# First scale and shift rows by a selector matmul, first transposes on ScalarE's queue, gate-matrix units in the v, f and q chunks

### Which function is being tuned?

```python
mod = silu(c) @ w_ada + b_ada                    # w_ada: 1024 x 3072
shift, scale, gate = split(mod, 3)
h = rmsnorm(x, norm_g) * (1 + scale) + shift
u, v, ga, q, f, i, gb = split(h @ w_in)          # w_in: 1024 x 3584, seven of 512 columns
a_out = u * (Wm @ layernorm(v) + b_sp) * silu(ga)        # chunks of 128 rows
o, S  = hgrn2(silu(q), f, i, S0)                         # gated recurrence, 4 heads of 128
b_out = rmsnorm(o) * silu(gb)
x = x + gate * (concat(a_out, b_out) @ w_out)    # w_out: 1024 x 1024
modf = silu(c) @ w_ada_f + b_ada_f               # w_ada_f: 1024 x 2048
y = rmsnorm(x, g_final) * (1 + scale_f) + shift_f
```

### What does the change do?

Six parts. The first sequence's scale and shift rows are spread over 128 partitions by four f32 matmuls with a selector matrix (a row of ones for sequence 0), copied out of PSUM by ScalarE; the write to DRAM stays, for later sequences. The four transposes of group 0 are issued from ScalarE's queue instead of SyncE's, and SyncE issues three more staging loads before the rows of group 0 and the rest right after them. Iteration 0 takes the "late" order, so that group 1 is modulated near its end. In iteration 1 the twelve modf units stand in the v, f, q and first two gb chunks, their casts move with them, and the gate row is written and read back after the first four units. The first four slices of `w_out` are loaded as soon as their buffers are free, and multiplied before the last four.

```diff
@@ pe_prologue
+        for c, R, v in ((2, GR6, 3), (3, GR6, 3), (0, SHR, 5), (1, SHR, 5)):
+            b = take(pe, ("sel", c), s_gb0, (3, 4, 1, 2)[c])
+            pe.wait_ge(s_gsh.sem, v)
+            mm(b[:, 0:512], SEL, R[:, c % 2, :], True).then_inc(s_sel.sem, 1)
@@ pe_iter
         for t in range(4):
             pe_v(pe, g, t)
+            if t % 2:
+                pe_modf(pe, it, t // 2)
         for h in range(4):
             pe_fm(pe, g, "f", h, OF, s_f, (s_th, s_th.at(g, h)))
             if h:
                 pe_ds(pe, p, h - 1)
+            pe_modf(pe, it, 2 + h)
         for h in range(4):
             pe_fm(pe, g, "q", h, OQ, s_q, (s_qs, s_qs.at(g, h)))
             pe_ds(pe, p, 3 + h)
-            pe_modf(pe, it, h)
+            pe_modf(pe, it, 6 + h)
         for h in range(4):
             pe_fm(pe, g, "gb", h, OGB, s_gb, (s_sgb, s_sgb.at(g, h)))
...
-            pe_modf(pe, it, 4 + h)
+            if h < 2:
+                pe_modf(pe, it, 10 + h)
         for h in range(4):
             pe_fm(pe, g, "ga", h, OGA, s_ga, (s_sg, s_sg.at(g, h)))
-            pe_modf(pe, it, 8 + h)
@@ act_prologue
-        act.wait_ge(d_scr.sem, 32)
-        act.dma_start(out=GB[:], in_=modscr[0:1, 3, :].partition_broadcast(128)).then_inc(d_gb.sem, 16)
-        act.dma_start(out=SHB[:], in_=modscr[0:1, 4, :].partition_broadcast(128)).then_inc(d_gb.sem, 16)
+        for c in (2, 3, 0, 1):
+            dst = (GB if c > 1 else SHB)[:, c % 2 * 512:c % 2 * 512 + 512]
+            nc.scalar.activation(dst, bank_of["sel", c][:, 0:512], AF.Copy)._wait_ge(s_sel.sem, (3, 4, 1, 2)[c]).then_inc(s_gb0.sem, 1)
+        for t in range(4):
+            act.wait_ge(s_h.sem, s_h.at(0, t))
+            act.dma_start_transpose(out=HT[:, :, t * 128:(t + 1) * 128], in_=hx(t)).then_inc(d_ht[t].sem, 16)
@@ act_iter, pool_iter (dve_iter alike)
-        late = it % 4 == 1 and it > 1
+        late = it == 0 or it % 4 == 1 and it > 1
@@ dve_iter
         for t in range(4):
             dve_bn(dve, g, t)
+            if t == 1:
+                dve_cast_f(dve, it, 0)
         dve_nb(dve, g)
-        dve_cast_w(dve, it, 2)
+        for i in (2, 3, 4):
+            dve_cast_w(dve, it, i)
...
+        dve_cast_f(dve, it, 2)
         for n in range(4):
             dve_st(dve, p, n)
...
+            if n == 0:
+                dve_cast_f(dve, it, 4)
+                dve_modr(dve, it, 0)
+            if n == 1:
+                dve_cast_f(dve, it, 6)
-        dve_cast_f(dve, it, 0)
+        dve_cast_f(dve, it, 8)
...
+            dve_modr(dve, it, 1)
             dve_h(dve, g + 1, 0)
-            dve_cast_f(dve, it, 2)
+            dve_cast_f(dve, it, 10)
...
         dve_rn(dve, p, 1)
+        for k in range(4):
+            dve_wout(dve, 0 if it == 1 else -1, k)
...
-        for k in range(8):
+        for k in range(4, 8):
             dve_wout(dve, 0 if it == 1 else -1, k)
@@ sp_program
-        for n in range(2, 5):
+        for n in range(2, 8):
             sp_stage(sp, n)
         for t in range(4):
             sp_xn(sp, 0, t)
-        for n in range(5, 13):
+        for n in range(8, 20):
             sp_stage(sp, n)
-        sp_ht(sp, 0)
         for t in range(3):
             sp_xn(sp, 1, t)
-        for n in range(13, 20):
-            sp_stage(sp, n)
-        sp_xn(sp, 1, 3)
         for n in range(20, 24):
             sp_stage(sp, n)
...
+        sp_xn(sp, 1, 3)
         sp_ht(sp, 1)
         sp_kt(sp, 0)
         for t in range(3):
             sp_xn(sp, 2, t)
         for n in range(24, 30):
             sp_stage(sp, n)
+        sp.wait_ge(s_modr.sem, 2)
+        sp.dma_start(out=modscr[:, 0, :], in_=MODR[:, 0:1024]).then_inc(d_scr.sem, 16)
+        for n in (30, 31):
+            sp_stage(sp, n)
+        sp.wait_ge(d_scr.sem, 48)
+        sp_gate(sp, 0)
+        for n in (32, 33):
+            sp_stage(sp, n)
         sp_xn(sp, 2, 3)
-        for n in range(30, 34):
-            sp_stage(sp, n)
         for n in (32, 33):
             sp.wait_ge(cast_of(n)[0].sem, cast_of(n)[1])
+        for k in range(4):
+            sp_wout(sp, 0, k)
         sp.wait_ge(s_modr.sem, 4)
-        sp.dma_start(out=modscr[:, 0, :], in_=MODR[:, 0:1024]).then_inc(d_scr.sem, 16)
...
         sp.wait_ge(d_scr.sem, 80)
-        sp_gate(sp, 0)
-        for k in range(8):
+        for k in range(4, 8):
             sp_wout(sp, 0, k)
```

More of the change, by code:

```diff
@@ L73, in build @@
     w_adaf = din("w_adaf", [D, 2 * D]); b_adaf = din("b_adaf", [1, 2 * D])
-    par1, par2, par3 = din("par1", [128, 64]), din("par2", [128, 1088]), din("par3", [2, 1280])
+    par1, par2, par3 = din("par1", [128, 192]), din("par2", [128, 1088]), din("par3", [2, 1280])
     modscr = nc.dram_tensor("modscr", [6, 5, D], F32, kind="Internal").ap()
@@ L106, in build @@
     BM = sb("BM", [128, 512], BF16); BMS = sb("BMS", [128, 64], BF16); NHALF = sb("NHALF", [128, 4])
-    PAR = sb("PAR", [128, 64]); SC = sb("SC", [128, 8, 6], BF16)
+    PAR = sb("PAR", [128, 192]); SC = sb("SC", [128, 8, 6], BF16)
     CT = PAR[:, 0:48].rearrange("p (k b) -> p k b", b=6); LBL = PAR[:, 48:56].rearrange("p (a h) -> p a h", a=2)
-    LNVG, GN = PAR[:, 56:60], PAR[:, 60:64]
+    LNVG, GN, SEL = PAR[:, 56:60], PAR[:, 60:64], PAR[0:6, 64:192]
     LBT = sb("LBT", [128, 4]); C0 = sb("C0", [128, 4]); C1 = sb("C1", [128, 4]); NC1 = sb("NC1", [128, 4])
@@ L177, in build @@
         ("d_gate", "d_gf", "d_shf", "d_spo", "d_smp", "d_lg", "d_vso", "d_sso", "d_ys", "d_xs"))
-    s_set, s_bm = sig("s_set"), sig("s_bm")
+    s_set, s_bm, s_sel, s_gb0 = sig("s_set"), sig("s_bm"), sig("s_sel"), sig("s_gb0")
     s_cst, s_lb, s_row, s_cg = sig("s_cst"), sig("s_lb"), sig("s_row"), sig("s_cg")
@@ L584, in act_prologue @@
         act.dma_start(out=modscr[:, 4, :].rearrange("b (j c) -> b j c", j=2), in_=SHR).then_inc(d_scr.sem, 16)
-        act.wait_ge(d_scr.sem, 32)
-        act.dma_start(out=GB[:], in_=modscr[0:1, 3, :].partition_broadcast(128)).then_inc(d_gb.sem, 16)
-        act.dma_start(out=SHB[:], in_=modscr[0:1, 4, :].partition_broadcast(128)).then_inc(d_gb.sem, 16)
+        for c in (2, 3, 0, 1):
[4 more added lines that the diff above has]
+            act.dma_start_transpose(out=HT[:, :, t * 128:(t + 1) * 128], in_=hx(t)).then_inc(d_ht[t].sem, 16)
     def act_cast_f(act, it, u):
-        if it != 1:
+        if it != 1 or u < 0:
             return
@@ L741, in act_iter @@
             act_sq2(act, q, t)
-        late = it % 4 == 1 and it > 1
+        late = it == 0 or it % 4 == 1 and it > 1
+        act_cast_f(act, it, 1)
         act_f(act, g, 0)
@@ L747, in act_iter @@
                 act_sq(act, g + 1, h - 1)
+            act_cast_f(act, it, 2 * h + 1 if h < 3 else -1)
             act_f(act, g, h)
-        act_cast_f(act, it, 1)
+        act_cast_f(act, it, 7)
         for h in range(4):
@@ L752, in act_iter @@
             if h == 1:
-                act_cast_f(act, it, 3)
-        act_cast_f(act, it, 5)
+                act_cast_f(act, it, 9)
+        act_cast_f(act, it, 11)
         for h in range(4):
             act_gb(act, g, h)
-            if h == 1:
-                act_cast_f(act, it, 7)
-        act_cast_f(act, it, 9)
         act_ga(act, g, 0)
@@ L763, in act_iter @@
         act_ga(act, g, 1)
-        act_cast_f(act, it, 11)
         if late:
@@ L949, in dve_xm @@
         if t == 0 and GR[g].smp:
-            dve.wait_ge(d_gb.sem, 32 * NSEQ + 64)
-        elif t == 0:
-            dve.wait_ge(d_gb.sem, 32 * (g // 4 + 1))
+            dve.wait_ge(d_gb.sem, 32 * (NSEQ - 1) + 64)
+        elif t == 0 and g == 0:
+            dve.wait_ge(s_gb0.sem, 4)
+        elif t == 0 and g > 3:
+            dve.wait_ge(d_gb.sem, 32 * (g // 4))
         v = xu(g, t)[:TS]
@@ L1135, in dve_iter @@
             dve_bn(dve, g, t)
+            if t == 1:
+                dve_cast_f(dve, it, 0)
         dve_nb(dve, g)
-        dve_cast_w(dve, it, 2)
-        late = sq >= 0
+        for i in (2, 3, 4):
+            dve_cast_w(dve, it, i)
+        late = it == 0 or sq >= 0
         if late:
@@ L1156, in dve_iter @@
             dve_st(dve, p, 4)
+            dve_modr(dve, it, 1)
             dve_h(dve, g + 1, 0)
-            dve_cast_f(dve, it, 2)
+            dve_cast_f(dve, it, 10)
             dve_st(dve, p, 5)
             dve_xm(dve, g + 1, 1)
-            dve_cast_w(dve, it, 3)
             dve_st(dve, p, 6)
             dve_h(dve, g + 1, 1)
-            dve_cast_f(dve, it, 4)
-            dve_modr(dve, it, 0)
             dve_st(dve, p, 7)
@@ L1169, in dve_iter @@
         dve_att(dve, p, 0)
-        dve_cast_f(dve, it, 6)
         dve_fin(dve, q, 0)
         dve_att(dve, p, 1)
+        dve_modr(dve, it, 2)
         dve_fin(dve, q, 1)
         dve_att(dve, p, 2)
-        dve_cast_f(dve, it, 8)
-        dve_cast_w(dve, it, 4)
+        dve_fin(dve, q, 2)
         dve_att(dve, p, 3)
-        dve_modr(dve, it, 1)
-        dve_fin(dve, q, 2)
-        dve_cast_f(dve, it, 10)
         dve_fin(dve, q, 3)
@@ L1184, in dve_iter @@
```

(5 more changed lines are left out.)

### Where does the old version spend its time?

One profiled execution on the slowest core, in us unless ns is written; L12 is line 12 of the kernel. 1 busy time (PEld: TensorE's weight loads), 2 busy tenths in 40 slices (PEclk: granted clock), 3 DMA queues, 4 the chain that ended last, 5 costly groups with the idle time before them and its releaser, 6 DMA issues.

```text
span 1462.7 us, 21478 instructions; the slowest of 8 cores (1452.9 to 1462.7 us)
## 1 busy us (share of the span) xinstructions
PE 1243.2 (85%) x6786; PEld 572.2 (39%) x6786; DVE 1061.4 (73%) x1527; ACT 695.5 (48%) x1193; POOL 760.1 (52%) x565
## 2 busy tenths in 40 slices
PE   2486785989998998999898989998989998998631
PEld 0232232444444443444444444444444444444310
DVE  1545557696869688978788888969697979676524
ACT  3043443555554555455555355555554554644422
POOL 0126303465656565647465565646565756555522
PEclk9698987999999999999999999999999999998665
DMA  9794557334333555262515643534236453331362
GB/s 290 217 286 122 174 187 226 84 131 108 130 87 136 132 200 120 83 147 85 155 47 128 211 152 80 144 101 127 77 137 173 159 130 130 62 115 31 106 171 78
DMA packets 157729, 199.63 MB, mean 136 GB/s; under 512 B 107306, under 2 KB 111402, under 8 KB 156596
## 3 DMA queue, kind: packets, MB, share of 16 engines
q1 hardware_dynamic: 157308, 197.16, 46.4%
q10 hardware_dynamic: 312, 1.10, 0.2%
HBM read 137.35 MB, written 35.45 MB: 118 GB/s over the span
## 4 chain that ended last, share of the span: by engine, by line
PE 52%; DVE 21%; DMA 9%; issue 9%; POOL 5%; ACT 2%; SPq 1%; DVEq 0%; ACTq 0%; POOLq 0%
PE bank L271 52%; DVE XU L954 5%; DVE X L1006 3%; DMA WOG<-w_ada 2%; POOL X L1324 2%; DVE E L1082 2%; DVE ST L1048 1%; DVE SG L1056 1%; DVE KI L1068 1%; DVE MIXB L1100 1%; DMA X<-w_in 1%; DVE KT L1099 1%; POOL RSTD L1295 1%; DVE ATT L1017 1%; DVE XU L962 1%
## 5 line engine op out<-in xcount | busy, mean ns | idle before, releaser
L271 PE MATMUL bank<-HT,Win 128*128 128x512 bf16 (+1 forms) x2720 | 624.9, 381 | 35.4 <-DVE SG L1056 11.1
L271 PEld LDWEIGHTS bank<-HT,Win 128*128 128x128 bf16 x2720 | 249.2, 101 | 324.0 <-issue 72.4
L271 PE MATMUL bank<-Win,HT 128*128 128x512 bf16 (+1 forms) x1040 | 251.9, 398 | 19.2 <-DMA HT<-XU 16.2
L1343 POOL TENSOR_TENSOR SBF<-ST,DEC 128x512 bf16<-128x512 f32 x124 | 183.0, 1478 | 61.3 <-DVE ST L1048 55.2
L1324 POOL TENSOR_TENSOR X<-X,SHF 128x1024 f32<-128x1024 f32 x64 | 165.9, 2602 | 77.8 <-DVE X L1006 77.8
L1048 DVE SCALAR_TENSOR_TENSOR ST<-ST,DEC,bank 128x128 f32<-128x128 f32 x496 | 138.7, 340 | 72.0 <-PE bank L271 69.8
L1364 POOL TENSOR_TENSOR MIXA<-SG,KI 128x512 bf16<-128x512 f32 (+1 forms) x68 | 104.3, 1537 | 135.3 <-DVE KI L1068 135.3
L271 PEld LDWEIGHTS bank<-Win,HT 128*128 128x128 bf16 (+1 forms) x1040 | 104.8, 102 | 145.6 <-issue 43.1
L271 PE MATMUL bank<-WOG,MIXA 128*128 128x512 bf16 x512 | 129.7, 392 | 20.7 <-DVE WOG L996 15.6
L1375 POOL TENSOR_TENSOR KI<-TH,EI 128x512 bf16<-128x512 f32 (+1 forms) x68 | 92.0, 1353 | 89.7 <-ACT EI L702 85.5
L954 DVE SCALAR_TENSOR_TENSOR XU<-XU,RSTD,GB 128x1024 f32<-128x1024 f32 x64 | 112.6, 1759 | 20.6 <-POOL RSTD L1295 14.7
(11 more groups left out here) (142 smaller groups left out, 1596.9 us busy)
## 6 DMA issues: line engine op xcount, KB each, us to landing
X<-xp SPq DMA_DIRECT2D x64, 512.0 KB, 7.1
yp<-X SPq DMA_DIRECT2D x64, 512.0 KB, 2.7
XU<-xp SPq DMA_DIRECT2D x63, 512.0 KB, 5.8
XU<-w_out SPq DMA_DIRECT2D x24, 512.0 KB, 4.4
X<-w_ada SPq DMA_DIRECT2D x8, 1024.0 KB, 8.4
X<-w_adaf SPq DMA_DIRECT2D x8, 1024.0 KB, 6.9
X<-w_in SPq DMA_DIRECT2D x6, 1024.0 KB, 14.6
WOG<-w_in SPq DMA_DIRECT2D x5, 1024.0 KB, 15.8
```

What stands on the lines that cost most here:

```text
L271: return nc.tensor.matmul(out, lhsT, rhs, start=start, stop=True, skip_group_check=True)
L1343: nc.gpsimd.tensor_tensor(SBF[:, n, :, :], S[:], dec.unsqueeze(2).broadcast_to([128, 4, 128]), ALU.mult).then_inc(s_sbf.sem, 1)
```

### What were the times without the change?

| what | us |
|---|---|
| median of 3 runs | 1467.02 (1464.7 to 1577.45) |
| profiled execution, own time | 1464.38 |
| its span on the slowest core (core 1) | 1462.7 |
| spans of all cores | 1452.9 to 1462.7 |
| TensorE busy | 1243.2 (85% of the span) |
| VectorE busy | 1061.4 (73%) |
| GpSimd busy | 760.1 (52%) |
| ScalarE busy | 695.5 (48%) |

### What was predicted before the run?

The prediction took the first 260 us to be bound by latency, a chain of loads, casts and small matmuls in in-order engines. Its terms, 6 + 6 + 20 = 32 us gained, gave 1435 us, range 1421 to 1452.

### Did it help?

About level: a run takes 0.44% more time than it did.

The changed kernel takes 1472.37 us (median of 8 runs, lowest 1469.94) against 1467.75 us for the kernel before (median of 8, lowest 1462.89): a ratio of 1.0044, 95% interval 1.0027 to 1.0061. It is slower by some 6 us, clear of the noise but within 2%, where 32 us less were forecast. All ratios here leave out the runs in which the cores of a die had a lower clock and took longer; a median over all runs includes them. The profiled execution took 1472.31 us, its span on the slowest core (now core 4) 1470.7 us.

A forecast was written before the change was run, and what follows sets the result against it.

The forecast's parts named there:

- 6 us for rows that no longer go through DRAM: Prologue: 10.5 us of DRAM write and broadcast replaced by f32 matmuls and PSUM copies of about 4.5 us; 6 us gained.
- 6 us for weights that come earlier: Front: staging loads leave the queue behind the transposes, shrinking a 16.95 us wait; 6 us net of group 1's late modulation.
- 20 us in iteration 1: Iteration 1, 123 us against an ordinary 79: of 44 us excess, 18 to 22 gained from unit waits and the tail.
- The change acts up to 260 us alone: Whole kernel: only the first 260 us change; ordinary iterations keep work and order, so later ones give no gain back.
- Modulating group 1 late costs part of the gain: End of iteration 0: group 1's transposes wait for its late modulation; already counted in the net 6 us for earlier weights.
- the tail: Iteration 1, about 22 us before the output projection: late output weights and gate; nearly vanishes with the gate after four units.
- ten unit loads: Iteration 1: ten loads of about 7 us through two buffers need some 42 us, against about 30 us of other work.
- The strongest way to no gain: Late modulation of group 1 holds its transposes and unit loads; TensorE stalls in v and f chunks; about 1470 us.

### Why was the prediction wrong?

The main cause of the measured slowdown: moving the weight loads ahead put them beside the first transposes. With nothing else changed, holding six loads back until these transposes had landed brought their time to landing from 11.8 to 3.1 us (median of the four on the slowest core; on the others from 6.9 to 11.5 without the hold), the first f matmul from 88.0 to 78.7 us, the output projection of the first group from 252.4 to 244.8 us (244.3 before the change), and the ratio to the kernel before from 1.0044 (1.0027 to 1.0061) to 0.9973 (0.9913 to 1.0032). The two intervals overlap a little; the first f matmuls of the eight cores do not (83.9 to 92.7 us, with the loads held 78.1 to 79.7).

That explains why the kernel became slower, and not the whole miss: with the loads held it is not told apart from the kernel before, where 32 us less were forecast. The forecast added 6 us for rows that no longer go through DRAM, 6 us for weights that come earlier, and 20 us in iteration 1. Two of the three terms failed. The weights' term came out as a loss, and the largest, iteration 1, at 1 to 3 us (3.0 in the changed kernel, 2.1 alone, 1.2 with the loads held): over the eight cores the change lost 11.1 us up to the end of iteration 0 and won back 3.0 us from there to the output projection.

Step by step (`KT` is the transpose that is issued at the end of iteration 0):

- *The change acts up to 260 us alone, and the rest follows at its own pace.* Right: the output projection of group 0 began 8.1 us later on the mean of the cores, and the spans grew by 7.7 us.
- *10.5 us of way through DRAM are replaced by 4.5 us of selector matmuls and copies: 6 us gained.* Wrong in size: the 4.5 us were worked out from no row, and the selector's matmuls alone take TensorE 6.6 us (50.44 to 57.0). They also stand ahead of the small constant matmuls, whose copies VectorE makes before the first modulation; in the old way those ran while the DMA was under way. From the sums on VectorE to the first modulation core 4 needed 15.3 us before (43.86 to 59.13) and 15.3 us after (47.77 to 63.05). With the way through DRAM put back into the new order of loads, the first modulation came 0.9 to 1.7 us later: that is the gain, not 6 us.
- *Staging loads no longer stand behind the transposes in the queue, and weights come earlier: 6 us more.* This is the step that failed first and made the kernel slower. The 6 us were not worked out; they left the transposes at their old length and took moving the loads as free. The wait of 16.95 us for a load of input weights did leave the chain, but 15.61 us for the transposes took its place: loads and transposes were under way together, and this end of the chain lost about 8.5 us (first f matmul 13.4 us later, first modulation 4.9 us later). The 4.9 us too come from the new order of loads, by the trace, though no run shows it by itself: the rows of group 0 are loaded behind three more weight stages, so ScalarE squares them from 34.74 instead of 25.36 us, and the casts behind the squares, which feed the scale and shift sums, are late.
- *Modulating group 1 late costs part of the gain.* Not borne out. With the loads held, putting iteration 0 back into the ordinary order, and the loads of group 1's rows ahead of six weight loads, moved its end (`KT`) from 143.9 to 146.3 us and the output projection from 244.8 to 245.8 us: the ordinary order was no better.
- *Of the 44 us by which iteration 1 exceeds an ordinary one, 18 to 22 us are gained, since the tail vanishes and unit loads hide behind v, f and q chunks.* The second step that failed, and the largest in size: with these parts alone on the front of before, the output projection began 2.1 us earlier. TensorE's waits in iteration 1, before, on core 4 (timeline, those over 1 us from the first unit on, the idle time and its releaser in brackets):

```profile
161.35 1.02 PE L271 MATMUL bank<-GF,SC 128*6 128x512 bf16 x4 [2.62 <-DVE GF L927]
...
169.02 1.02 PE L271 MATMUL bank<-GF,SC 128*6 128x512 bf16 x4 [1.37 <-DVE GF L927]
...
179.04 3.57 PE L271 MATMUL bank<-HT,Win 128*128 128x512 bf16 x8 [5.88 <-DVE WOG L938]
...
199.12 3.57 PE L271 MATMUL bank<-HT,Win 128*128 128x512 bf16 x8 [5.09 <-DVE WOG L938]
...
247.00 6.37 PE L271 MATMUL bank<-WOG,MIXA 128*128 128x512 bf16 x16 [15.47 <-DVE WOG L996]
```

and after:

```profile
159.12 1.86 PE L271 MATMUL bank<-GF,SC 128*6 128x512 bf16 x4 [7.40 <-DVE GF L936]
...
173.16 1.23 PE L271 MATMUL bank<-GF,SC 128*6 128x512 bf16 x4 [4.52 <-DVE GF L936]
...
194.90 1.86 PE L271 MATMUL bank<-MIXA,SC 128*6 128x512 bf16 x4 [2.87 <-ACT MIXA L607]
201.51 3.38 PE L271 MATMUL bank<-HT,Win 128*128 128x512 bf16 x8 [4.75 <-DVE WOG L947]
...
245.51 1.24 PE L271 MATMUL bank<-JUNK,ONESM 128*128 128x512 bf16 x2 [4.68 <-DVE SG L1067]
...
258.12 5.81 PE L271 MATMUL bank<-WOG,MIXA 128*128 128x512 bf16 x16 [6.77 <-DVE WOG L1007]
```

The wait ahead of the output projection fell from 15.47 to 6.77 us, but 4.68 us came up ahead of the sums of squares (`JUNK`, `ONESM`), since VectorE now multiplies four slices of `w_out` (up to 244.19 us) shortly before the step that these wait for: the tail has 11.45 us of waits where it had 15.47, and did not vanish. The waits at units and the chunks behind them grew, from 14.96 to 19.54 us. So the five waits of before sum to 30.4 us and the six of after to 31.0. TensorE takes its program in order, and a unit placed early holds up every chunk behind it: the first unit (7.40 us) waits for a cast that stands behind the last modulations of group 1 on VectorE, the third (4.52 us) for a load that SyncE issues only behind `KT`. The forecast had ten unit loads take some 42 us; the five rounds of the ladder, each a load and a cast, took 52.4 us (162.82 to 215.24). Leaving out eight unit loads shortened the stretch from `KT` to the output projection from 99.1 to 91.1 us, so these loads cost 8.0 us. Nor was the gate's early arrival used in full: the last four slices of `w_out` waited for VectorE to reach the first four, late in its order. With the slices multiplied earlier, the wait for them was gone, and the output projection came 1.8 us earlier on the mean of all cores, 3.6 us on the four that had kept the higher clock.
- *The strongest way to no gain, 1470 us.* Modulating group 1 late was to hold its transposes and the unit loads behind them, so that TensorE stalls in the v and f chunks. The time came out there (1472.37 us), and the stalls did occur, at the first unit for VectorE's late modulations and at the third for a load behind them. But the agreement in time is in good part luck. With the loads held the stalls remain (6.60 and 5.85 us on core 4) and the slowdown is gone; with the ordinary order besides, the stalls shrink to 2.21 and 2.16 us and the output projection comes no earlier. By these runs group 1 was late because the whole front was late, not for its place in the order.

What stays open: what is left of iteration 1's excess once units and slices are taken out (91.1 us against 65.4 in an ordinary iteration), what the later rows of group 0 cost by themselves, and what the change gives with the old order of loads in the prologue.

### What carries over to other kernels?

Loads moved ahead in a queue also move beside whatever ran alone there. Before counting the gain, list the short transfers that the next engine waits for in that stretch, and price them under load, or let the loads wait for them. Work put into an earlier place of an in-order engine gains only if its input is there by then: count the loads' pace (a round through two buffers, here 8 to 13 us) against the work between two places. And when a piece of a chain is cut out, ask what ran beside it, for that is the next to bind.

### What did the runs show of the hardware?

On the slowest core, a DMA transpose of 128 rows landed 3.1 us after its issue with the weight loads held back and 11.8 us (median of four; 15.6 the longest) with three weight loads of 1 MB issued beside it, though transposes and loads were on different engines' queues; on the eight cores the median was 6.9 to 11.8 us. The Trainium skill, page "DMA: Bandwidth & Descriptors", section "Issuing engines are not separate DMA queues", says that DMAs issued from different engines run on the same 16 DMA engines and interleave; the trace agrees, and puts a price on it.

While TensorE waited for these transposes its granted clock stood at the lower of its two levels (0.50, 1.2 GHz, from 76 to 82 us on core 4), and eight 128x512 matmuls took 3.57 us; with the loads held the clock was 1.00 there and eight took 1.89 us. So 9.8 us of waits cost TensorE 13.1 us there.
